# Eight-core decoder step: x in two halves, fewer modulation blocks in round 0, forget gate between the own projections, retention state ahead of the heads

## The edit

x is loaded and turned in two halves of 512 columns; the second half is loaded behind the first weight chunk and turned between the first chunk's products. The 64 later modulation blocks are spread 18, 28, 18 over the rounds, where a vector's sums may now be split over two rounds and joined when they are folded. In all rounds' loads up to the end of the first FFN's last in-products, the queue waits for the split of the current chunk and no longer for that of the next. The rest of the constants and small tables load at the end of round 0. In the even mixer the forget gate, the turned keys and the log-sigmoid are put between the own projections; the prefix sums follow directly behind these. The retention state is computed ahead of the heads.

```diff
 def ada_after():
-    plan, i = {(0, 0, 1): (4, 5), (0, 0, 2): (6, 7)}, FIRST
-    for g in range(FG):
-        steps = {0: (4, 5, 6), 10: (0, 1, 2, 4)}.get(g, (0, 1, 2, 3, 4, 5, 6) if g < ROUNDS[0][1] else (0, 1, 2, 4, 5, 6))
-        for step in steps:
+    plan = {(0, 0, 1): (4, 5), (0, 0, 2): (6, 7)}
+    i = FIRST
+    for g in range(1, FG):
+        for step in (0, 1, 2, 3, 4, 5, 6) if ROUNDS[1][0] <= g < ROUNDS[1][1] else (0, 1, 2, 4, 5, 6):
             plan[(g, step // 4, step % 4)] = (i,)
             i += 1
...
             def w_refill(c):
-                while next_w[0] < FREE_FROM + 6 and (WIDE_FROM if next_w[0] == NEW_SLOT else before_in_slot(next_w[0])) <= c + 1:
+                ahead = 0 if c < WIDE_FROM - 1 else 1
+                while next_w[0] < FREE_FROM + 6 and (WIDE_FROM if next_w[0] == NEW_SLOT else before_in_slot(next_w[0])) <= c + ahead:
                     load_chunk()
...
-            for j in range(TT):
-                sp.dma_start(x[:, j, :], a["x_in"][j * 128:(j + 1) * 128, :]).then_inc(ev(f"x_in{j}"), 16)
+            load_x(0)
+            for i in range(1, 4):
+                ada_load()
             load_chunk()
-            for i in range(1, FIRST):
+            load_x(1)
+            for i in range(4, FIRST):
                 ada_load()
...
+                    if q == 0:
+                        if k:
+                            pe.wait_ge(ev("x_right"), k)
+                        else:
+                            pe.wait_ge(ev("x_rest"), 16 * TT)
+                        turn_x(k, 1, 2)
+                    for i in ADA_AFTER.get((0, q, k), ()):
+                        ada(i)
...
+            def between(name):
+                if name == "kf":
...
+                    for t in range(KT):
+                        mm = parts(ps[0:NH, 2, :].rearrange("p (j c) -> p j c", j=TT), (fg_hi[:, t, :], fg_lo[:, t, :]), (hi[:, :, t, :], lo[:, :, t, :]),
+                                   t == 0, t == KT - 1)
+                    mm.then_inc(ev("fg_made"), 1)
+                if name == "qf":
+                    pe.wait_ge(ev("kr_roped"), TT)
+                    for j in range(TT):
...
+                            mm = pe.transpose(ps[:, 4 + j, m * 128:(m + 1) * 128], kr_tok[:, j, m * 128:(m + 1) * 128], ident)
+                        mm.then_inc(ev("kr_turned"), 1)
+                if name == "qr":
...
+                    pe.wait_ge(ev("logf_steps"), 2)
...
+                        mm = pe.transpose(ps[:, 5, j * NH:(j + 1) * NH], logf[:, j * 128:(j + 1) * 128], ident[0:NH, 0:NH])
+                    mm.then_inc(ev("logf_summed"), 1)
...
+            pe.wait_ge(ev("tail_made"), TT)
+            pe.wait_ge(ev("q_wide_made"), SLOTS)
+            for m in range(4):
+                for j in range(TT):
+                    mm = pe.matmul(ps[:, 1, m * 128:(m + 1) * 128], kr_tok[:, j, m * 128:(m + 1) * 128],
+                                   vr_tok[:, j, m * 128:(m + 1) * 128], start=j == 0, stop=j == TT - 1)
+            mm.then_inc(ev("ret_state_turned"), 1)
...
             fox_scores(0)
+            pe.wait_ge(ev("ret_state_made"), 2)
             fox_scores(1)
...
+            scale_first(0)
+            cut_until(0)
+            low_first(0)
+            x_right()
+            scale_first(1)
             cut_until(1)
-            dve.wait_ge(ev("cond_cut"), 1)
...
-            scale_first(1)
...
+            low_first(1)
```

More of the change, by code:

```diff
@@ L165, in ada_used_after, with round_of, sums_plan, sums_after @@
 def ada_used_after(g, step):
[L167 to L174, removed]
+    return max([FIRST] + [i + 1 for (h, q, k), items in ADA_AFTER.items() for i in items if 0 < h and (h, 4 * q + k) <= (g, step)])
+def round_of(g):
+    return [r for r, (g0, g1) in enumerate(ROUNDS) if g0 <= g < g1][0]
+def sums_plan():
+    ends = {}
+    for (g, q, k), items in ADA_AFTER.items():
+        for i in items:
+            if i >= FIRST:
+                ends[(i // KT, round_of(g))] = (g, 4 * q + k, i)
+    return [(quad, r, g, step, i) for (quad, r), (g, step, i) in ends.items()]
+SUMS = sums_plan()
+ROUND_OF_ADA = {i: round_of(g) for (g, q, k), items in ADA_AFTER.items() for i in items}
+def sums_after(g, step):
+    return [n for n, (_, _, h, at, _) in enumerate(SUMS) if (h, at) == (g, step)]
+def closes(n):
+    return SUMS[n][4] % KT == KT - 1
+def parts_of(quad):
+    return [n for n, v in enumerate(SUMS) if v[0] == quad]
 def out_tiles(n):
@@ L404, in build_step @@
         cond_act = put("cond_act", [128, KT, 32], R_HTS)
[L405 to L409, removed]
+        ada_sums, mod_rows, ada_bias, ada_part = (put(t, [128, 512], R_T + KB8 + u * 2048) for u, t in enumerate((
+            "ada_sums", "mod_rows", "ada_bias", "ada_part")))
         first_ada = [*ada_w, *(put(f"ada_w{3 + s}", [128, 4, 512], R_G + s * KB8) for s in range(4)), put("ada_w7", [128, 4, 512], R_GATE)]
@@ L645, in _ @@
                 ada_load()
+            load_chunk()
             ada_bias_load(1)
[L647 to L653, removed]
             for r, (g0, g1) in enumerate(ROUNDS):
@@ L761, in _ @@
                                    tail[:, j, :].unsqueeze(2).to_broadcast([128, NH, HD]), ALU.mult).then_inc(ev("tail_made"), 1)
+            pool.wait_ge(ev("w_used"), FREE_FROM)
+            for s in range(SLOTS):
+                gather(a["cache_k"], pages[:, s, :, :].rearrange("p g c -> p (g c)"), s, f"pages_in{s}")
+            pool.memset(p_pad[:, :, :, :], 0.0).then_inc(ev("p_blank"), 1)
             for s in range(SLOTS):
@@ L803, in ada @@
                 into = ps[:, ada_bank(i), :]
[L804 to L812, removed]
-                else:
[L814 to L817, removed]
+                if i < FIRST:
+                    first, last = i % 4 == 0, i % 4 == 3
+                else:
+                    first, last = i % KT == 0 or ROUND_OF_ADA[i - 1] < ROUND_OF_ADA[i], i in [v[4] for v in SUMS]
+                    if first:
+                        pe.wait_ge(ev("sums_copied"), STAGES + parts_of(i // KT - 2)[-1] + 1 if i // KT > 2 else STAGES)
@@ L818, in ada, with first_turn @@
+                pe.wait_ge(*ada_landed(i))
+                for u in range(4):
+                    mm = pe.matmul(into[32 * u:32 * u + 32, :], cond_act[:, 2 * (i % 4) + u // 2 if i < FIRST else i % KT, :],
+                                   (first_ada[i] if i < FIRST else ada_w[i % ADA_RING])[:, u, :], start=first, stop=last)
                 mm.then_inc(ev("ada_used"), 1)
-            def first_turn(half):
-                pe.wait_ge(ev("sums_copied"), half + 1)
+            def first_turn(stage):
+                pe.wait_ge(ev("sums_copied"), stage + 1)
@@ L823, in first_turn @@
                 for t in range(4):
-                    mm = pe.matmul(ps[:, 3, 6 * (4 * half + t):6 * (4 * half + t) + 6], ada_sums[:, 128 * t:128 * t + 128], cst("sel_first"),
-                                   start=True, stop=True)
+                    at = 24 * stage + 6 * t
+                    mm = pe.matmul(ps[:, 3, at:at + 6], ada_sums[:, 128 * t:128 * t + 128], cst("sel_first"), start=True, stop=True)
                 mm.then_inc(ev("first_turned"), 1)
             def fold(quad):
-                pe.wait_ge(ev("sums_copied"), quad + 2)
@@ L831, in fold @@
-                pe.matmul(ps[:, fold_bank(quad), :], cst("fold"), ada_sums[:, :], start=True, stop=True).then_inc(ev("folded"), 1)
+                n = parts_of(quad)
+                pe.wait_ge(ev("sums_copied"), STAGES + n[-1] + 1)
+                mm = pe.matmul(ps[:, fold_bank(quad), :], cst("fold"), ada_sums[:, :], start=True, stop=len(n) == 1)
+                if len(n) > 1:
+                    mm = pe.matmul(ps[:, fold_bank(quad), :], cst("fold"), ada_part[:, :], start=False, stop=True)
@@ L833, in turn_tile, with turn_x @@
+                mm.then_inc(ev("folded"), 1)
+            def turn_x(j, half, bank):
+                for t in range(4):
+                    mm = pe.transpose(ps[:, bank, t * 128:(t + 1) * 128], x[:, j, (4 * half + t) * 128:(4 * half + t + 1) * 128], ident)
+                mm.then_inc(ev("turned"), 1)
             def turn_tile(n, j, bank):
                 for half in range(2):
-                    if n:
-                        pe.wait_ge(ev("normed"), j + 1)
+                    pe.wait_ge(ev("normed"), j + 1)
@@ L853, in _, with first_products @@
             first_turn(0)
+            def first_products(q):
+                w = weights(AT["in", 0, 0, q])
+                tiles = range(4 * q, 4 * q + 4)
+                for k, col in enumerate((0, 256, 128, 384)):
+                    into = ps[:, 4 + k, :]
+                    if k == 0:
+                        for t in tiles:
+                            pe.wait_ge(ev("h_hi"), t + 1)
+                            for u, part in enumerate(w(t % 4 * 512, 128)):
+                                pe.matmul(into, part, big_hi[0][:, t, :], start=t + u == 0, stop=False)
+                        for t in tiles:
```

(138 more changed lines are left out.)

247 lines of the change are left out of this document (106 added, 141 removed).

## The program it belongs to

```python
mods = (silu(c) @ w_ada[l] + b_ada[l]).reshape(B, 1, 9, D)
f = swiglu(x * (1 + sc) + sh, w_ffn_in, w_ffn_out)
x = layernorm(ALPHA * x + 0.5 * g * f, ln_g, ln_b)
h = x * (1 + sc) + sh
# even layer: 8 forgetting heads and 8 retention heads side by side
qf, kf, vf, fg, qr, kr, vr, gr = split(h @ w_in)
logf = log_sigmoid(fg + b_f); c = cumsum(logf)
of = softmax(qf kf^T / 8 + c_q - c_k, causal) @ vf
S  = sum_j decay^(T-1-j) * kr_j^T vr_j          # state_ret_prompt, an output
yr = silu(gr) * head_norm(retention(qr, kr, vr))
y  = concat(of, yr) @ w_out
# odd layer: gated depthwise convolution of width 3
```

## Where the time went without the edit

| | |
|---|---|
| median of 3 runs | 1126.81 us (1125.34 to 1189.35) |
| profiled execution | 1125.21 us; span 1122.8 us on the slowest core |
| spans of the 8 cores | 1114.6 to 1122.8 us |
| TensorE busy | 1039.6 us (93%) |
| VectorE, ScalarE busy | 618.7 us (55%), 447.3 us (40%) |
| bytes moved | 274.14 MB, mean 244 GB/s |
| chain that ended last | TensorE 77%, VectorE 9%, DMA 5%, ScalarE 4% |

### Profiler output for the unedited kernel

How to read it: one execution, slowest core, us unless ns; L and a number is a source line. 1 busy time by engine, 2 the same in 40 slices (tenths; PEclk the granted TensorE clock), 3 DMA queues, 4 the chain that set the end, 5 groups by cost and what they waited for, 6 DMA issues and landing times.

```text
span 1122.8 us, 11729 instructions; the slowest of 8 cores (1114.6 to 1122.8 us)
## 1 busy us (share of the span) xinstructions
PE 1039.6 (93%) x4797; PEld 679.5 (61%) x4797; DVE 618.7 (55%) x649; ACT 447.3 (40%) x456; POOL 22.1 (2%) x36
## 2 busy tenths in 40 slices
PE   3889899999999999997999799989999999978995
PEld 2546457866667766686887347756655665545663
DVE  1332122332222522355443567389999999989986
ACT  2222112112222221237224531157776776646773
POOL 0000000000000000000000200000000000000000
PEclk9799899999999999998999865699999999989998
DMA  9989976367785278463223724589999999999970
GB/s 268 336 276 331 293 252 232 113 228 287 289 290 210 75 299 294 169 177 122 104 84 103 264 112 150 184 279 323 327 345 328 344 337 335 325 342 308 339 280 11
DMA packets 42088, 274.14 MB, mean 244 GB/s; under 512 B 6300, under 2 KB 7004, under 8 KB 10804
## 3 DMA queue, kind: packets, MB, share of 16 engines
q1 hardware_dynamic: 39796, 260.76, 68.1%
q0 software_dynamic: 2240, 12.63, 3.5%
HBM read 271.93 MB, written 1.44 MB: 243 GB/s over the span
## 4 chain that ended last, share of the span: by engine, by line
PE 77%; DVE 9%; DMA 5%; ACT 4%; issue 2%; SPq 1%; DVEq 0%; ACTq 0%
PE ps L792 63%; PE ps L816 6%; DMA ada_w<-w_ada 5%; DVE w_lo L1585 3%; ACT w_hi L1251 2%; PE ps L1080 1%; PE ps L1155 1%; PE ps L1104 1%; PE ps L1108 1%; PE ps L831 1%; DVE x L2000 1%; DVE stats L2001 1%; PE ps L1121 1%; PE ps L1036 1%; PE ps L1130 0%
## 5 line engine op out<-in xcount | busy, mean ns | idle before, releaser
L1585 DVE TENSOR_TENSOR w_lo<-raw,w_hi 128x2048 fp32r<-128x2048 f32 x162 | 370.3, 2291 | 264.3 <-ACT w_hi L1251 263.6
L1251 ACT ACTIVATE w_hi<-raw 128x2048 fp32r<-128x2048 f32 x166 | 317.4, 1913 | 303.0 <-PE ps L792 271.2
L792 PE MATMUL ps<-w_hi,h_hi 128*68 128x512 f32 (+1 forms) x416 | 164.9, 396 | 7.5 <-DVE w_lo L1585 6.6
L792 PE MATMUL ps<-w_hi,h_lo 128*68 128x512 f32 (+1 forms) x416 | 163.8, 394 | 0.0
L792 PE MATMUL ps<-w_lo,h_hi 128*68 128x512 f32 (+1 forms) x416 | 163.4, 393 | 0.0
L792 PE MATMUL ps<-h_hi,w_hi 128*128 128x512 f32 x376 | 156.3, 416 | 0.0
L792 PE MATMUL ps<-h_hi,w_lo 128*128 128x512 f32 x376 | 147.7, 393 | 0.0
L792 PE MATMUL ps<-h_lo,w_hi 128*128 128x512 f32 x376 | 147.6, 393 | 0.0
L792 PEld LDWEIGHTS ps<-h_hi,w_hi 128*128 128x128 f32 x376 | 71.3, 190 | 70.8 <-issue 58.1
L816 PE MATMUL ps<-ada_w,cond_act 128*32 128x512 f32 x576 | 82.4, 649 | 28.1 <-DMA ada_w<-w_ada 28.1
L792 PEld LDWEIGHTS ps<-w_hi,h_hi 128*68 128x68 f32 (+1 forms) x416 | 62.6, 151 | 38.8 <-DVE w_lo L1585 7.3
(11 more groups left out here) (303 smaller groups left out, 989.3 us busy)
## 6 DMA issues: line engine op xcount, KB each, us to landing
raw<-w_all SPq DMA_DIRECT2D x166, 1024.0 KB, 13.6
ada_w<-w_ada SPq DMA_DIRECT2D x72, 1024.0 KB, 9.2
x<-x_in SPq DMA_DIRECT2D x4, 512.0 KB, 10.6
ada_bias<-b_ada SPq DMA_DIRECT2D x8, 256.0 KB, 4.8
m_lng<-ln_g POOLq DMA_DIRECT2D x5, 272.0 KB, 6.5
m_lnb<-ln_b POOLq DMA_DIRECT2D x5, 272.0 KB, 10.3
m_gate<-mods POOLq DMA_DIRECT2D x5, 264.0 KB, 5.5
decay<-t_decay SPq DMA_DIRECT2D x1, 1088.0 KB, 8.8
```

What stands on the lines that cost most here:

```text
L792: mm = pe.matmul(into, l, r, start=first and step == 0, stop=final and step == 2)
L1251: act.activation(w_hi[cut][:, :], raw[slot][:, :], ACT.Identity).then_inc(ev("hi_done"), 1)
L1585: dve.tensor_tensor(w_lo[cut][:, :], raw[slot][:, :], w_hi[cut][:, :].bitcast(F32), ALU.subtract).then_inc(ev("lo_dve"), 1)
```

## On the chip

The edit cost 1.2% of the run time.

The changed kernel takes 1138.39 us (median) where the kernel before takes 1126.07 us on the same chip: ratio 1.0116, 95% interval 1.0099 to 1.0133. It is 1.2% slower, where 1105 us was forecast. The profiled execution took 1138.04 us, on its slowest core 1135.7 us. Some executions of every kernel are slower, with the cores of one die or of both at a lower granted clock; ratios compare the other executions.

The account below looks back on a forecast made before the run. Three stretches were to decide: round 0's block waits, round 1's transfers, and the chain from projections to behind the heads. From 1126.8 us, 11 us off for the first FFN and 11 for the even mixer: about 1105 us, range 1093 to 1119.

Parts of the forecast that it names:

- one half from the first FFN: First FFN: 16 us less waiting in round 0, 5 us more in round 1, net 11 us won.
- one half from the even mixer: Projections to behind the heads: heads 10 us earlier, 3 us behind them, net 13, minus 2 for new waits.
- The waits for modulation blocks in round 0, of which 16 us were to go: First FFN, round 0: of TensorE's 28.1 us wait, some 9 us mostly stay, 16 us of the rest go.
- x loaded and turned by halves, put at nothing: Start of first FFN: first products come forward, but the second half's work delays the next chunk; nothing counted.
- what could make the kernel slower: Round 1 transfer-bound and x's second half idling TensorE, about 1131 us; chance of slower by over 2%: 0.05.
- Round 1, to cost 5 us: First FFN, round 1: nine transfers per group need about 32 us against some 30.5 us of TensorE; 5 us added.
- the prefix sums were to finish 14 us earlier: Even mixer, between projections and heads: the log-sigmoid's chain hides between the own projections; sums finish 14 us earlier.
- The store of k, taken at its old price behind the sums: Even mixer, ahead of the heads: the store still stands behind the prefix sums; no extra time counted.
- 10 us earlier were forecast: Start of the heads: sums 14 us earlier, partly eaten by the retention state's 5.89 us; heads 10 us earlier.
- Behind the heads 3 us were to be won: Behind the heads: the retention state's 5.89 us of matmuls vanish, less a wait for the slots' softmax: 3 us.

Follow-up runs that it names:

- the mended kernels: The changed kernel with gathers behind state load and stores (1.0059), log-sigmoid step ahead of splits (1.0071), gates one group earlier (1.0082), round 2's blocks 7, 7, 4 (inconclusive), or all four (0.9946).
- the four edits together: The changed kernel with gathers behind state load and stores, log-sigmoid step ahead of splits, gates one group earlier, round 2's blocks 7, 7, 4: 1116.88 us, ratio 0.9946.

## Afterwards

### Why the prediction was wrong

The forecast was 1105 us, 22 us less than before, one half from the first FFN and one half from the even mixer. The kernel took 1138.4 us instead of 1126.1. **The main cause: moved work came to stand where the critical chain had to wait for it, and the sum held none of these waits.** Two of them come from the order of work on VectorE (the gates' load and the log-sigmoid's last step), one from transfers in flight together (the gathers of pages and the store of k). Each undone alone won some 4, 5 and 6 us, in this order. Undone together, with round 2's modulation blocks laid earlier besides, they bring the kernel from 1.0116 to 0.9946 of the time before. That is some 6 us won and not 22, so the gains themselves were also counted too high: with all of this undone the first FFN is 3.4 us ahead at the first residual of its last round, and the even mixer wins 5.1 us.

- **The waits for modulation blocks in round 0, of which 16 us were to go: near in size, and partly by luck.** This wait fell by 15.0 us, from 28.1 to 13.1. But 17.0 us of it, and not some 9, lay ahead of the first products, so only 11.1 us were left behind them; these all went. Ahead of the products 3.9 us went, and in their place TensorE waited 6.4 us for the split of the first chunk. Round 0's in-products ended 17.1 us earlier (163.6 against 180.7 us), of which about 6 us are the matmuls of six blocks (1.0 us each) that only moved to later rounds.
- **The step that failed in the first FFN: the gates' load was not in the sum.** The two tiles of residual gates were loaded at the end of the second group; the change loads them at the end of round 0 (a line that the excerpt of the diff leaves out). There the last of these loads landed 13.5 us after its issue, VectorE waited 9.9 us for it, and the splits of the first out-weights stand behind on VectorE. TensorE stopped for 4.7 us, and from the last gating to the end of round 0's residuals it took 55.7 us instead of 47.7. With the load one group earlier that stretch took 47.9 us and the ratio fell from 1.0116 to 1.0082.
- **x loaded and turned by halves, put at nothing: it cost more than it gave.** First products began at 34.3 instead of 36.5 us, but the second chunk's at 61.2 instead of 55.3: TensorE waited 7.0 us for its split, which stands on VectorE behind the scaling of the second half. The first group ended 3.2 us later although three blocks, some 3 us, had left it. The forecast had named this among what could make the kernel slower; no run put it back alone.
- **Round 1, to cost 5 us because nine transfers per group would outlast TensorE's work: the size was near, the reason wrong.** In-products took 121.1 us instead of 114.9. Four blocks' matmuls are 4 us of that; TensorE was busy throughout, with the DMA engines at 0.93. Nine transfers per group fitted.
- **The end of round 2 was not in the sum.** Its in-products took 92.2 us instead of 85.5; two blocks' matmuls are 2 us of it. The last block now comes two steps later, and a split set that shares its memory with the ring of blocks waits for it (471.3 against 465.5 us). Laid earlier, the blocks brought the stretch 2.5 us, but no gain in the time could be shown. With the first FFN's changes alone, and the even mixer as before, the kernel was 0.54% slower than before.
- **The step that failed in the even mixer: the prefix sums were to finish 14 us earlier, because the log-sigmoid's chain would hide between the own projections.** They ended at 653.4 instead of 652.5 us, or 3.6 us earlier counting from the 4.5 us that the first FFN had lost. Hiding needs a free engine. ScalarE finished the logarithm at 631.1 us, but VectorE's log-sigmoid step stood behind two weight splits and a rotation and came at 640.8 us; TensorE, which turns its result between the projections, waited 10.2 us. With that one step ahead of the splits the wait was 3.7 us and the ratio 1.0071. With the other costs undone as well the sums ended 13.2 us earlier than before.
- **The store of k, taken at its old price behind the sums: wrong by 9 us.** The gathers of 4 MB of pages wait for the last product that reads their memory: the forget gate's before, the last own projection now. Before, they were issued at 637.4 us and had landed (11.5 us) when the store was issued at 654.4. Now they are issued at 650.2 us and the store at 658.8, while they run: it took 13.9 us instead of 4.9, the state's load 13.3 instead of 2.6, and the heads started 13.4 us later than before, where 10 us earlier were forecast (14 less the retention state's 5.89 would itself be 8). With the gathers behind both, the store took 4.25 us, and the ratio was 1.0059.
- **Behind the heads 3 us were to be won: 0.8 us were.** From the heads' end to the mixer's first residual it is 24.7 us instead of 25.5, though 5.89 us of matmuls left. The two products behind them took 8.02 and 7.28 us instead of 5.28 and 5.77: TensorE's clock, below. None of the mended kernels undid this; with the four edits together the products took 8.07 and 7.29 us.

The small transfers behind the gathers took 13.9 and 13.3 us, and 4.25 and 2.7 us with the gathers held back. The Trainium skill, "DMA: Bandwidth & Descriptors", section "Queues, rings and completion order", says that a transfer's completion mark lands only after every earlier write of that DMA engine, across its queues. By that rule a small store issued behind a gather is reported done only when the gather's earlier writes are; the traces agree in direction, but no run here tells this from plain sharing of bandwidth.

### What to carry to other kernels

Moving a piece of work off the critical chain is worth its duration only if, in its new place, nothing on the chain stands behind it on its engine or among the transfers in flight; list for each moved piece what comes next on its engine and what transfer runs there. Here a log-sigmoid step of 1.5 us behind two splits cost some 5 us, and a load one group too late some 4 us. When a late step shortens, the transfers that used to hide under it come into the open: place small stores and loads that gate the next stage ahead of bulk gathers (some 6 us here). And a tile's load belongs one stage ahead of the wait for it. A wait that is to be removed should also be split by place before it is priced: 17.0 of the 28.1 us here lay ahead of the first products, where the change could win little.

### What the runs showed of the hardware

A store of 136 KB and a load of 256 KB, issued 6 to 9 us behind gathers of 4 MB from another engine's queue, took nearly as long as the gathers (13.9 and 13.3 us against 14.9), although they had their own queue. With the gathers held back they took 4.25 and 2.7 us; a store of 128 KB that then came right behind the gathers took 13.3 us instead of 2.0.

Work that looks removable can keep the clock up. Windows around the heads' end (us busy by engine, then granted clock, DMA share, GB/s): before, the heads' last part, the retention state's matmuls, the slots' product and the first out-product's stretch:

```profile
708.00:714.90 6.90, 6.41 (x45) 5.74 (x44) 0.65 (x2) 0.61 (x3) 0.00 (x0) 0.50 0.40 141
714.90:720.80 5.90, 5.90 (x36) 5.78 (x40) 3.88 (x10) 0.63 (x1) 0.00 (x0) 0.62 0.58 193
720.80:726.10 5.30, 5.30 (x37) 1.42 (x37) 0.72 (x2) 2.34 (x4) 2.14 (x4) 1.00 0.53 138
730.40:736.20 5.80, 5.80 (x25) 3.50 (x26) 3.48 (x4) 3.18 (x2) 0.00 (x0) 1.00 0.98 334
```

and after, without those matmuls there, the heads' last part, the slots' product and the out-product:

```profile
722.00:728.30 6.30, 5.81 (x39) 5.16 (x38) 0.65 (x2) 0.40 (x1) 1.77 (x4) 0.50 0.32 75
729.10:737.20 8.10, 8.04 (x37) 1.89 (x38) 3.85 (x9) 2.21 (x3) 0.00 (x0) 0.66 0.98 269
741.50:748.80 7.30, 7.28 (x25) 4.25 (x26) 3.47 (x4) 3.21 (x2) 0.00 (x0) 0.77 0.97 329
```

In the heads' last part both run at the lower level, 0.50 (1.2 GHz). Before, the clock rose to 2.4 GHz while the retention state's matmuls ran, and the products behind them had all of it (1.00). After, each of those products ran in part at the lower level (0.66 and 0.77 on average), which cost 2.7 and 1.5 us, most of what the removed 5.89 us should have won. The Trainium skill, "TensorE: Matmul & The Clock Gate", section "Part 1: The HAM clock gate (the "warmup" mystery)", says that the lower level is the default and that activity releases it. These rows agree in part: the clock rises behind busy matmuls (0.50, 0.62, 1.00 in sequence), but in the heads' last 6.9 us it stayed at 0.50 though TensorE was busy for 6.41 us of them. So it did over the whole of the heads before the change (659.3 to 714.9 us): busy for 53.6 of 55.6 us by the profile, clock 0.50.

With the whole even mixer put back, so that the retention state's matmuls stood behind the heads again, and the first FFN as changed, the slots' product and the out-product read:

```profile
726.40:731.70 5.30, 5.30 (x38) 1.41 (x37) 0.69 (x1) 2.34 (x4) 2.14 (x4) 1.00 0.48 134
736.00:741.80 5.80, 5.72 (x25) 3.51 (x26) 3.44 (x5) 3.27 (x2) 0.00 (x0) 1.00 1.00 323
```

In every run that kept the retention state ahead of the heads the slots' product took 7.2 to 8.3 us. So the cost comes with the even mixer's change; that the retention state's place is its cause is likely, but was not tried by putting it back alone.
